# Scores of both head parities in one two-bank PSUM tile: one Exp and one bias multiply instead of two

## The chip, the cores and the metric

One Trainium2 chip, all 8 cores. Every core runs the same program on its own data, without talking to the others: one prompt sequence of 2048 frames and four sample sequences of 32 frames. The metric is the device time in microseconds of the slowest core.

## The reference: what is computed

One layer of a hybrid encoder on activations of width 1024. The input is RMS-normalised and projected by one matrix (1024 x 3072) into an LRU path with its gate and into q, k, v and an attention gate (each 512 wide: 8 heads of 64). The LRU path is a causal convolution of width 4, block-diagonal gates and a linear scan over positions. The attention path is

```
s  = einsum(q, k) * 64 ** -0.5 + bias[head, clip(rel)]
pr = softmax(s)
o  = einsum(pr, v)
```

with q and k RMS-normalised per head; each 64-frame chunk sees itself and the 8 chunks before it (band of 512). Both paths are multiplied by SiLU of their gates, concatenated, projected by a 1024 x 1024 matrix and added to the input; then a per-layer embedding, gated by a sigmoid of another 1024 x 1024 projection, is added. The sample sequences do the same with 512 cached keys and values each. Outputs: both results, the last keys and values, convolution rows and LRU states.

## The kernel before, in words

The program is written engine by engine through a small helper class `K`. `K.op` (line 92) issues one instruction on an engine and `K.grp` (line 101) a group of matmuls; both first call `_deps` (line 67), which makes the issuing engine wait for the last writer of each `Buf` that it reads, and for the last writer and all readers of each `Buf` that it writes. What decides about a wait is the `Buf` object, not the address: two slices that share a `Buf` wait for each other. Each engine executes its instructions in the order in which the program issues them. A `Ring` (line 137) hands out buffers in turn.

The work comes in five blocks (line 768): four of 512 prompt frames and one of the 128 sample frames (4 x 32). In each block: normalise and transpose (`front_a`, `front_b`), project q and k (`qk1`, `qk2`), v and the attention gate (`mm_tm`), the LRU input and gate (`xlgl`), the LRU itself (`ga_pair`, twice), then attention (`attn_block`, line 523, or `attn_sample`, line 630), then the output part (`back_a`, `back_a2`, `back_b`). A block's attention has no other work beside it: `attn_block` is called with empty lists of LRU work (line 834), and only the tail of the second `ga_pair` on DVE overlaps its first items.

Heads are split by parity: even heads lie in partitions 0 to 63 of the transposed q and k, odd heads in 64 to 127. `attn_block` makes a list of items; an item is one pair of 128 query frames (p, four in a block) and one tile of 128 key frames (kt, up to five). The items of one p are called a chunk here: block 0 has chunks of 1, 2, 3 and 4 items, blocks 1 to 3 have four chunks of 5 each; 70 items in all. An item has three parts:

- `QK(i)`, line 533: 4 matmuls for each parity (line 545), each parity into its own PSUM bank of 128 x 512 fp32.
- `EXP(i)`, line 549: for each parity an Exp on ACT from the bank to a bf16 tile PT (line 555), and on DVE a multiply of PT by EB, the exponential of the bias (line 557).
- `PV(i)`, line 560: for each parity 4 matmuls (line 566) with PT as weights and the values (with a column of ones) as moving data, accumulated over the chunk in one bank per parity.

After the last item of a chunk `EPI(p)` (line 570) divides on DVE by the sums, parity by parity (lines 518 and 519), and multiplies by the gate (line 575); `TR(p)` (line 577) transposes the result on PE (line 580) and copies it on ACT (line 582) to mixT. The order of the program is written out by hand in the loop at line 589:

```
for i in range(n):
    QK(i + 1)
    EXP(i)
    PV(i)
    TR(pending)
    EPI(p)        # after the last item of a chunk
```

So PE runs QK(i+1), PV(i), QK(i+2), PV(i+1) and so on. The score banks are a ring of two pairs, and the PT tiles a ring of four, two items each. QK(i+2) writes the banks that EXP(i) read.

`attn_sample(s)` transposes the cached keys, computes all scores of one sample, and then (loop at line 666), for each parity: Exp of the cached part (line 669) into PT, Exp of the new part (line 670) into PTn, five multiplies on DVE (lines 673 and 677), and a group of 20 small matmuls (lines 684 and 686), issued at line 688. The two parities have their own PT tile and `Buf`. The next sample's keys and values are loaded by DMAs on the queue of POOL (lines 612 to 628). After that come the epilogue, a transpose and a copy to mixT (line 696).

PSUM has seven banks of 512 fp32 columns and one of 1024 bf16 columns for transposes (line 248). `mmr` is the ring of five banks for the projections and the LRU, `pvb` the two PV banks, `scpr` the two score pairs, made of banks of `mmr`, and `mm2` the ring of all seven for the output part (line 250).

Of the kernel before, what the change touches and what calls it, by code (L numbers as in the profile page):

```python
# [147 lines left out]
def build_nc(STAGE=99):  # L148
# [21 lines left out]
    with ExitStack() as es:  # L170
        k = K(nc, es)
        pe, act, dve, pool, sp, pq = k.pe, k.act, k.dve, k.pool, k.sp, k.pq
# [17 lines left out]
        EB = k.sb("EB", [128, 8, 640], BF16)  # L190
# [4 lines left out]
        B_EB = Buf("EB")  # L195
# [25 lines left out]
        vaug = k.sb("vaug", [128, 8, 8, 65], BF16); B_v = [Buf() for _ in range(8)]  # L221
        gas = k.sb("gas", [128, 4, 512], BF16); B_gas = [Buf() for _ in range(4)]
        gass = gas[0:32, :, :]; B_gass = B_gas
        PTr = Ring([(k.sb("PT%d" % i, [128, 512], BF16), Buf()) for i in range(4)])
        PTnr = Ring([(k.sb("PTn%d" % i, [128, 128], BF16), Buf()) for i in range(2)])
        rden = k.sb("rden", [128, 8], F32); B_rden = Buf()
        o32, B_o32 = T1r.items[0]
# [17 lines left out]
        FsbB = gater.items[1][0][0:8, 0:384]; B_FB = gater.items[1][1]  # L245
        B_zd = Buf("zd")

        banks = [(k.ps("bank%d" % i, [128, 512], F32), Buf("bank%d" % i)) for i in range(7)]
        trb = (k.ps("ptr", [128, 1024], BF16), Buf("banktr"))
        mmr = Ring([banks[0], banks[1], banks[4], banks[5], banks[6]]); gabr = mmr; pvb = [banks[2], banks[3]]; scpr = Ring([(banks[4], banks[5]), (banks[6], banks[1])]); mm2 = Ring(banks[0:7])  # L250

        def x_src(tile):
            return xp[tile * 128:(tile + 1) * 128, :] if tile < 16 else xs
# [269 lines left out]
        def attn_block(blk, ga1s, ga2s):  # L523
            items = []
            for p in range(4):
                P = 4 * blk + p
                kts = [kt for kt in range(5) if P - 4 + kt >= 0]
                for kt in kts:
                    items.append((p, kt, kt == kts[0], kt == kts[-1]))
            st = {}  # L530
            oms = {}

            def QK(i):
                p, kt, first, last = items[i]
                P = 4 * blk + p
                g0 = 128 * (P - 4 + kt)
                kb = g0 // 512; slot = kb % 2; col = slot * 512 + g0 % 512
                vt = (g0 // 128) % 8
                scp = scpr.get()
                pts = [PTr.get(), PTr.get()]  # L540
                st[i] = (scp, pts, vt)
                for par in range(2):
                    psc, Bsc = scp[par]
                    hb = par * 64
                    k.grp([lambda e, a=a: e.matmul(psc[:, a * 128:(a + 1) * 128], lhsT=kT[hb:hb + 64, a, col:col + 128],  # L545
                                                   rhs=qnT[hb:hb + 64, a, p * 128:(p + 1) * 128], start=True, stop=True) for a in range(4)],
                          reads=B_kT[slot] + B_qnT, writes=[Bsc])

            def EXP(i):
                p, kt, first, last = items[i]  # L550
                scp, pts, vt = st[i]
                for par in range(2):
                    psc, Bsc = scp[par]
                    pt, Bpt = pts[par]
                    k.op(act, lambda e: e.activation(out=pt[:], in_=psc[:], func=AF.Exp, scale=0.125), reads=[Bsc], writes=[Bpt])  # L555
                    ebv = EB[:].rearrange("p (a b) m -> p a b m", b=2)[:, :, par, 512 - 128 * kt:640 - 128 * kt]
                    k.op(dve, lambda e: e.tensor_tensor(out=pt[:].rearrange("p (h q) -> p h q", h=4), in0=pt[:].rearrange("p (h q) -> p h q", h=4),  # L557
                                                        in1=ebv, op=ALU.mult), reads=[Bpt, B_EB], writes=[Bpt])

            def PV(i):  # L560
                p, kt, first, last = items[i]
                scp, pts, vt = st.pop(i)
                for par in range(2):
                    pt, Bpt = pts[par]
                    ppv, Bpv = pvb[par]
                    k.grp([lambda e, a=a: e.matmul(ppv[:, a * 65:(a + 1) * 65], lhsT=pt[:, a * 128:(a + 1) * 128], rhs=vaug[:, vt, 2 * a + par, :],  # L566
                                                   start=(first and a == 0), stop=last, skip_group_check=True) for a in range(4)],
                          reads=[Bpt, B_v[vt]], writes=[Bpv])

            def EPI(p):  # L570
                om, Bom = omr.get()
# [58 lines left out]
        def attn_sample(s):  # L630
# [35 lines left out]
            for par in range(2):  # L666
                psc, Bsc = scp[par]; psn, Bsn = scn[par]
# [247 lines left out]
```

How the kernel before makes its waits and increments, by code:

```python
    def _deps(self, eng, reads, writes):  # L67
        deps = []
        for b in reads:
            if b.w is not None:
                deps.append(b.w)
        for b in writes:
            if b.w is not None:
                deps.append(b.w)
            deps.extend(b.r)
        for (sem, val) in deps:
            if sem is eng.sem:
                if eng.kind == "pe":
                    continue
            if eng.waited.get(id(sem), 0) >= val:
                continue
            eng.h.wait_ge(sem, val)
            eng.waited[id(sem)] = val
# [8 lines left out]
    def op(self, eng, fn, reads=(), writes=()):  # L92
        self._deps(eng, reads, writes)
        inst = fn(eng.h)
        eng.cnt += 1
        inst.then_inc(eng.sem, 1)
        tok = (eng.sem, eng.cnt)
        self._mark(tok, reads, writes)
        return tok
# [1 line left out]
    def grp(self, fns, reads=(), writes=()):  # L101
        eng = self.pe
        self._deps(eng, reads, writes)
        inst = None
        for fn in fns:
            inst = fn(eng.h)
        eng.cnt += 1
        inst.then_inc(eng.sem, 1)
        tok = (eng.sem, eng.cnt)
        self._mark(tok, reads, writes)
        return tok
# [16 lines left out]
    def finish(self):  # L128
        last = {}
        for (sem, val) in self.out_toks:
            if last.get(id(sem), (None, 0))[1] < val:
                last[id(sem)] = (sem, val)
        for (sem, val) in last.values():
            self.sp.h.wait_ge(sem, val)
```

## Time and profile before

| | |
|---|---|
| median of 2 runs | 1101.18 us (1101.13 to 1101.23) |
| the profiled execution, its own time | 1103.1 us |
| its span on the slowest core (core 3) | 1102.1 us |
| spans of the eight cores | 1092.7 to 1102.1 us |
| mean granted TensorE clock of the cores | 0.734 to 0.744 of full speed |
| busy: PE, weight loads, DVE, ACT, POOL | 574.3, 289.4, 309.1, 490.3, 101.7 us |

The profile is of one execution, so terms worked out from it belong to 1103.1 us; the median is 1.9 us lower. PE is TensorE, DVE is VectorE, ACT is ScalarE, POOL is GpSimd, SP is the queue of SyncE. "L555" is line 555. In a group the tile written stands left of the arrow and the tiles read right of it. In a timeline, neighbouring instructions of one kind are merged: the start in us, the time from the first's start to the last's end, engine, line, operation, tiles, shapes and count; a bracket says how long the engine was idle before and who released it.

### The profile page before, as it was taken

To read this page: it belongs to the slowest core of one execution; us is meant where nothing else is said; L and a number is where in the kernel's file an instruction comes from. 1 tells how busy PE (TensorE), PEld (TensorE's weight loads), DVE (VectorE), ACT (ScalarE), POOL (GpSimd) and SP (SyncE) were. 2 spreads that over 40 slices of the span, in tenths; PEclk is the share of its full clock that TensorE was granted. 3 is DMA by queue.
4 is the path that set the end of the run, shared out by engine and by line. 5 is a ranking of instruction groups with operands and counts; after the bars stand their busy time and mean duration, and the time that the engine had idled before them with its cause. 6 is when DMAs were issued, how large, how long until landed. Compare 5 with 4: busy or idle time off the path is not lost.

```text
span 1102.1 us, 11957 instructions; the slowest of 8 cores (1092.7 to 1102.1 us)
## 1 busy us (share of the span) xinstructions
PE 574.3 (52%) x3666; PEld 289.4 (26%) x3666; DVE 309.1 (28%) x634; ACT 490.3 (44%) x785; POOL 101.7 (9%) x137
## 2 busy tenths in 40 slices
PE   0013791056646915665588166746872666472344
PEld 0001340032322403332233043312331433242331
DVE  0110203243222036432210454312215532113321
ACT  0022547334445475443555653345555534346322
POOL 5300000001300000013000000210100012101110
PEclk9999895558958955688689556786995568666556
DMA  9998100501140000012300000130020042104450
GB/s 162 142 167 139 30 1 12 151 1 41 41 157 1 1 0 2 1 42 79 119 1 1 0 1 1 51 107 20 31 105 0 1 44 62 57 11 63 39 47 21
DMA packets 62725, 53.75 MB, mean 49 GB/s; under 512 B 45576, under 2 KB 52240, under 8 KB 62608
## 3 DMA queue, kind: packets, MB, share of 16 engines
q0 software_dynamic: 48800, 16.58, 14.6%
q1 hardware_dynamic: 13864, 36.42, 10.1%
q8 instruction: 31, 0.51, 0.2%
q14 instruction: 30, 0.25, 0.1%
HBM read 57.80 MB, written 14.72 MB: 66 GB/s over the span
## 4 chain that ended last, share of the span: by engine, by line
PE 41%; ACT 19%; DVE 14%; issue 11%; DMA 10%; SPq 1%; DVEq 1%; POOL 1%; ACTq 0%; POOLq 0%
PE bank L356 9%; PE bank L755 8%; PE bank L393 7%; PE bank L725 5%; DMA xt<-xp 3%; DMA zd<-zd 3%; PE bank L566 3%; DVE hs L501 2%; ACT PT L555 2%; PE bank L545 2%; ACT xn L730 2%; DVE PT L557 2%; ACT T L373 2%; ACT hnT L744 2%; ACT T L374 1%
## 5 line engine op out<-in xcount | busy, mean ns | idle before, releaser
L356 PE MATMUL bank<-mixT,w_in_sb 128*128 128x512 bf16 (+1 forms) x640 | 140.8, 381 | 17.5 <-DVE qnT L377 11.0
L566 PE MATMUL bank<-vaug,PT 128*128 128x65 bf16 x560 | 49.2, 238 | 117.3 <-DVE PT L557 113.8
L349 PE MATMUL ptr<-ident,xn 128*128 128x128 bf16 x136 | 17.2, 307 | 158.3 <-DVE xn L343 78.0
L763 POOL TENSOR_TENSOR xt<-xt,gate 128x512 f32<-128x512 f32 x34 | 43.0, 1264 | 566.2 <-DVE gate L762 342.8
L755 PE MATMUL bank<-w_pg_sb,hnT 128*128 128x512 bf16 x272 | 89.1, 486 | 0.0
L555 ACT ACTIVATE PT<-bank 128x512 bf16<-128x512 f32 x140 | 74.3, 602 | 29.1 <-PE bank L545 28.6
L356 PEld LDWEIGHTS bank<-mixT,w_in_sb 128*128 128x128 bf16 x640 | 63.2, 108 | 87.1 <-issue 38.2
L393 PE MATMUL bank<-w_in_sb,mixT 128*128 128x512 bf16 (+1 forms) x296 | 74.2, 417 | 10.8 <-DVE kT L387 7.0
L557 DVE TENSOR_TENSOR PT<-PT,EB 128x512 bf16<-128x512 bf16 x140 | 57.5, 424 | 66.9 <-ACT PT L555 44.9
L725 PE MATMUL bank<-w_out_sb,mixT 128*128 128x512 bf16 x272 | 70.4, 421 | 0.5 <-ACT mixT L696 0.5
L566 PEld LDWEIGHTS bank<-vaug,PT 128*128 128x128 bf16 x560 | 33.7, 120 | 138.1 <-issue 136.6
L349 PEld LDWEIGHTS ptr<-ident,xn 128*128 128x128 bf16 x136 | 13.2, 138 | 163.0 <-issue 163.0
L762 DVE TENSOR_TENSOR gate<-bank,gate 128x512 f32<-128x512 f32 x34 | 23.5, 691 | 99.5 <-ACT gate L761 99.5
L730 ACT ACTIVATE xn<-xt 128x1024 bf16<-128x1024 f32 x17 | 18.0, 1058 | 75.0 <-DVE xt L727 75.0
L545 PE MATMUL bank<-qnT,kT 64*128 64x128 bf16 x560 | 45.2, 304 | 7.4 <-ACT T L487 4.8
L480 PE MATMUL bank<-xcb,wab_sb 128*128 128x512 bf16 (+1 forms) x20 | 8.8, 442 | 73.6 <-DVE xcb L474 70.9
L393 PEld LDWEIGHTS bank<-w_in_sb,mixT 128*128 128x128 bf16 (+1 forms) x296 | 30.7, 105 | 53.6 <-issue 25.4
L338 ACT ACTIVATE xn<-xt 128x1024 bf16<-128x1024 f32 x17 | 17.9, 1052 | 59.1 <-DMA xt<-xp 51.6
L755 PEld LDWEIGHTS bank<-w_pg_sb,hnT 128*128 128x128 bf16 x272 | 32.2, 121 | 45.6 <-issue 30.6
L725 PEld LDWEIGHTS bank<-w_out_sb,mixT 128*128 128x128 bf16 x272 | 29.0, 107 | 38.7 <-issue 13.4
L364 ACT ACTIVATE xcb<-bank 128x512 bf16<-128x512 f32 (+1 forms) x40 | 21.3, 532 | 37.2 <-PE bank L356 37.0
L377 DVE SCALAR_TENSOR_TENSOR qnT<-bank,qkg_sb,T 128x512 bf16<-128x512 f32 (+1 forms) x20 | 13.4, 671 | 83.0 <-ACT T L374 80.6
(146 smaller groups left out, 879.3 us busy)
## 6 DMA issues: line engine op xcount, KB each, us to landing
xt<-xp SPq DMA_DIRECT2D x32, 512.0 KB, 4.3
yp<-xt SPq DMA_DIRECT2D x16, 512.0 KB, 3.0
w_in_sb<-w_in POOLq DMA_DIRECT2D x24, 256.0 KB, 34.7
w_out_sb<-w_out POOLq DMA_DIRECT2D x1, 2048.0 KB, 67.5
w_pg_sb<-w_pg POOLq DMA_DIRECT2D x1, 2048.0 KB, 75.0
vaug<-cv POOLq DMA_DIRECT2D x16, 128.0 KB, 7.5
gate<-zd SPq DMA_DIRECT2D x8, 160.0 KB, 2.5
T<-zd SPq DMA_DIRECT2D x8, 160.0 KB, 2.4
```

The lines of the kernel that those rows point to most:

```text
L349: k.grp([lambda e, c=c: e.transpose(out=tp[:, c * 128:(c + 1) * 128], in_=xn[:, c * 128:(c + 1) * 128], identity=ident[:]) for c in range(8)],
L356: k.grp([lambda e, kc=kc: e.matmul(pt[:, 0:N], lhsT=w_in_sb[:, kc, f * 128:(f + 1) * 128], rhs=xnT[:, kc, 0:N], start=(kc == 0), stop=(kc ...
L393: k.grp([lambda e, kc=kc: e.matmul(pt[0:M, :], lhsT=xnT[:, kc, M0:M0 + M], rhs=w_in_sb[:, kc, col0:col0 + 512], start=(kc == 0), stop=(kc ...
L545: k.grp([lambda e, a=a: e.matmul(psc[:, a * 128:(a + 1) * 128], lhsT=kT[hb:hb + 64, a, col:col + 128], rhs=qnT[hb:hb + 64, a, p * 128:(p + ...
L555: k.op(act, lambda e: e.activation(out=pt[:], in_=psc[:], func=AF.Exp, scale=0.125), reads=[Bsc], writes=[Bpt])
L557: k.op(dve, lambda e: e.tensor_tensor(out=pt[:].rearrange("p (h q) -> p h q", h=4), in0=pt[:].rearrange("p (h q) -> p h q", h=4), in1=ebv, ...
L566: k.grp([lambda e, a=a: e.matmul(ppv[:, a * 65:(a + 1) * 65], lhsT=pt[:, a * 128:(a + 1) * 128], rhs=vaug[:, vt, 2 * a + par, :], start=(f ...
L725: k.grp([lambda e, kc=kc, n=n: e.matmul(pt[:], lhsT=mixT[:, kc, jl * 128:(jl + 1) * 128], rhs=w_out_sb[:, kc, n * 512:(n + 1) * 512], star ...
L730: k.op(act, lambda e: e.activation(out=hn[:], in_=xt[:], func=AF.Square, accum_out=pssq[:, tile:tile + 1]), reads=[Bx, B_c2], writes=[Bhn, ...
L755: k.grp([lambda e, kc=kc, n=n: e.matmul(pg_[:], lhsT=hnT[:, kc, :], rhs=w_pg_sb[:, kc, n * 512:(n + 1) * 512], start=(kc == 0), stop=(kc = ...
L762: k.op(dve, lambda e: e.tensor_tensor(out=gt[:], in0=pe_[:], in1=gt[:], op=ALU.mult), reads=[Be, Bgt], writes=[Bgt])
L763: k.op(pool, lambda e, n=n: e.tensor_tensor(out=xt[:, n * 512:(n + 1) * 512], in0=xt[:, n * 512:(n + 1) * 512], in1=gt[:], op=ALU.add), re ...
```

## The change

The two parities of an item get one two-bank score tile of 1024 fp32 columns (scA or scB), and one PT tile of 1024 columns with one `Buf`; the PT ring has two of these instead of four halves. `EXP(i)` issues one Exp over 1024 columns and one multiply over 1024 columns. `PV(i)` takes its weights from the two halves of the tile. In `attn_sample` the two parities get the two halves of one PT tile, and thereby the same `Buf` `BP_`; its instructions stay as they are. The PSUM banks are renamed, and the order in the rings `mmr` and `mm2` changes.

```diff
-        PTr = Ring([(k.sb("PT%d" % i, [128, 512], BF16), Buf()) for i in range(4)])
+        PTr = Ring([(k.sb("PT%d" % i, [128, 1024], BF16), Buf()) for i in range(2)])
...
-        banks = [(k.ps("bank%d" % i, [128, 512], F32), Buf("bank%d" % i)) for i in range(7)]
+        b0 = (k.ps("bank0", [128, 512], F32), Buf("bank0"))
         trb = (k.ps("ptr", [128, 1024], BF16), Buf("banktr"))
-        mmr = Ring([banks[0], banks[1], banks[4], banks[5], banks[6]]); gabr = mmr; pvb = [banks[2], banks[3]]; scpr = Ring([(banks[4], banks[5]), (banks[6], banks[1])]); mm2 = Ring(banks[0:7])
+        pvb = [(k.ps("pv%d" % i, [128, 512], F32), Buf("pv%d" % i)) for i in range(2)]
+        scA = k.ps("scA", [128, 1024], F32); scB = k.ps("scB", [128, 1024], F32)
+        hA = [(scA[:, 0:512], Buf("Alo")), (scA[:, 512:1024], Buf("Ahi"))]
+        hB = [(scB[:, 0:512], Buf("Blo")), (scB[:, 512:1024], Buf("Bhi"))]
+        mmr = Ring([b0, hA[0], hA[1], hB[0], hB[1]]); gabr = mmr
+        scpr = Ring([(hA[0], hA[1], scA), (hB[0], hB[1], scB)])
+        mm2 = Ring([b0, pvb[0], pvb[1], hA[0], hA[1], hB[0], hB[1]])
...
-                pts = [PTr.get(), PTr.get()]
+                pts = PTr.get()
...
-                scp, pts, vt = st[i]
-                for par in range(2):
-                    psc, Bsc = scp[par]
-                    pt, Bpt = pts[par]
-                    k.op(act, lambda e: e.activation(out=pt[:], in_=psc[:], func=AF.Exp, scale=0.125), reads=[Bsc], writes=[Bpt])
-                    ebv = EB[:].rearrange("p (a b) m -> p a b m", b=2)[:, :, par, 512 - 128 * kt:640 - 128 * kt]
-                    k.op(dve, lambda e: e.tensor_tensor(out=pt[:].rearrange("p (h q) -> p h q", h=4), in0=pt[:].rearrange("p (h q) -> p h q", h=4),
-                                                        in1=ebv, op=ALU.mult), reads=[Bpt, B_EB], writes=[Bpt])
+                scp, (pt, Bpt), vt = st[i]
+                k.op(act, lambda e: e.activation(out=pt[:], in_=scp[2][:], func=AF.Exp, scale=0.125), reads=[scp[0][1], scp[1][1]], writes=[Bpt])
+                ebv = EB[:].rearrange("p (a b) m -> p b a m", b=2)[:, :, :, 512 - 128 * kt:640 - 128 * kt]
+                k.op(dve, lambda e: e.tensor_tensor(out=pt[:].rearrange("p (b a q) -> p b a q", b=2, a=4), in0=pt[:].rearrange("p (b a q) -> p b a q", b=2, a=4),
+                                                    in1=ebv, op=ALU.mult), reads=[Bpt, B_EB], writes=[Bpt])
...
-                    pt, Bpt = pts[par]
                     ppv, Bpv = pvb[par]
-                    k.grp([lambda e, a=a: e.matmul(ppv[:, a * 65:(a + 1) * 65], lhsT=pt[:, a * 128:(a + 1) * 128], rhs=vaug[:, vt, 2 * a + par, :],
+                    k.grp([lambda e, a=a: e.matmul(ppv[:, a * 65:(a + 1) * 65], lhsT=pt[:, (par * 4 + a) * 128:(par * 4 + a + 1) * 128], rhs=vaug[:, vt, 2 * a + par, :],
...
             scp = scpr.get(); scn = scpr.get()
-            pts = [PTr.get(), PTr.get()]
+            P_, BP_ = PTr.get()
+            pts = [(P_[:, 0:512], BP_), (P_[:, 512:1024], BP_)]
```

## Rows read from the trace of the kernel before

**Rows 1.** Windows view: stage; busy time (instructions) per engine, TensorE clock, DMA, GB/s.

```profile
412.00:459.00 47.00, 25.22 (x321) 17.48 (x322) 29.54 (x69) 24.23 (x45) 0.00 (x0) 0.50 0.01 1
1024.00:1074.00 50.00, 21.37 (x385) 18.69 (x386) 15.32 (x60) 14.47 (x28) 9.87 (x12) 0.50 0.52 47
```

**Rows 2.** Page, section 5: costliest groups; count, busy, mean, idle before, releaser.

```profile
L566 PE MATMUL bank<-vaug,PT 128*128 128x65 bf16 x560 | 49.2, 238 | 117.3 <-DVE PT L557 113.8
...
L555 ACT ACTIVATE PT<-bank 128x512 bf16<-128x512 f32 x140 | 74.3, 602 | 29.1 <-PE bank L545 28.6
...
L557 DVE TENSOR_TENSOR PT<-PT,EB 128x512 bf16<-128x512 bf16 x140 | 57.5, 424 | 66.9 <-ACT PT L555 44.9
```

**Rows 3.** Timeline of ACT, block 1: start, duration, line, count, idle before.

```profile
439.88 2.06 ACT L555 ACTIVATE PT<-bank 128x512 bf16<-128x512 f32 x4
442.70 2.19 ACT L555 ACTIVATE PT<-bank 128x512 bf16<-128x512 f32 x4 [0.76 <-PE bank L545]
445.53 1.09 ACT L555 ACTIVATE PT<-bank 128x512 bf16<-128x512 f32 x2 [0.63 <-PE bank L545]
...
450.37 2.06 ACT L555 ACTIVATE PT<-bank 128x512 bf16<-128x512 f32 x4
```

**Rows 4.** Timeline of DVE, the same stretch.

```profile
440.57 1.90 DVE L557 TENSOR_TENSOR PT<-PT,EB 128x512 bf16<-128x512 bf16 x4 [2.24 <-ACT PT L555]
...
445.83 0.18 DVE L518 RECIPROCAL rden<-bank 128x4 f32<-128x4 f32 x1 [0.41 <-PE bank L566]
...
448.07 0.75 DVE L557 TENSOR_TENSOR PT<-PT,EB 128x512 bf16<-128x512 bf16 x2
```

**Rows 5.** Timeline of PE, the same stretch.

```profile
441.14 0.87 PE L566 MATMUL bank<-vaug,PT 128*128 128x65 bf16 x8 [1.31 <-DVE PT L557]
441.95 0.62 PE L545 MATMUL bank<-qnT,kT 64*128 64x128 bf16 x8
442.50 0.62 PE L566 MATMUL bank<-vaug,PT 128*128 128x65 bf16 x8
443.05 0.62 PE L545 MATMUL bank<-qnT,kT 64*128 64x128 bf16 x8
...
448.63 0.71 PE L566 MATMUL bank<-vaug,PT 128*128 128x65 bf16 x8 [2.14 <-DVE PT L557]
449.16 0.61 PE L580 MATMUL ptr<-ident,om 128*128 128x128 bf16 x4
```

**Rows 6.** Groups by line: other widths of the same engines.

```profile
L351 ACT ACTIVATE mixT<-ptr 128x1024 bf16<-128x1024 bf16 x17 | 17.4, 1021 | 16.1 <-PE ptr L349 16.1
...
L673 DVE TENSOR_TENSOR PT<-PT,EB 128x128 bf16<-128x128 bf16 x32 | 7.2, 224 | 30.9 <-ACT PT L669 28.0 <-DVE PT L673 0.5
...
L497 DVE TENSOR_TENSOR T<-T,xc 128x512 f32<-128x512 f32 (+1 forms) x20 | 12.2, 608 | 27.8 <-ACT T L487 27.8
```

**Rows 7.** Timelines of ACT and DVE, a three-item and a block's first chunk.

```profile
227.65 2.06 ACT L555 ACTIVATE PT<-bank 128x512 bf16<-128x512 f32 x4
...
230.78 0.18 DVE L518 RECIPROCAL rden<-bank 128x4 f32<-128x4 f32 x1 [0.54 <-PE bank L566]
...
420.27 2.19 ACT L555 ACTIVATE PT<-bank 128x512 bf16<-128x512 f32 x4 [4.73 <-PE bank L545]
...
424.85 0.18 DVE L518 RECIPROCAL rden<-bank 128x4 f32<-128x4 f32 x1
```

**Rows 8.** Timelines of ACT, DVE and PE, second sample: one pass.

```profile
1040.50 0.60 ACT L669 ACTIVATE PT<-bank 128x512 bf16<-128x512 f32 x1
...
1041.82 1.21 DVE L673 TENSOR_TENSOR PT<-PT,EB 128x128 bf16<-128x128 bf16 x4
...
1043.84 0.17 DVE L518 RECIPROCAL rden<-bank 32x4 f32<-32x4 f32 x1 [0.68 <-PE bank L686]
...
1045.01 0.17 DVE L518 RECIPROCAL rden<-bank 32x4 f32<-32x4 f32 x1 [0.48 <-PE bank L686]
...
1043.54 0.41 PE L684 MATMUL bank<-vaug,PT 128*32 128x65 bf16 x4
```

More of the change, by code:

```diff
@@ L550, in EXP @@
                 p, kt, first, last = items[i]
-                scp, pts, vt = st[i]
-                for par in range(2):
-                    psc, Bsc = scp[par]
-                    pt, Bpt = pts[par]
-                    k.op(act, lambda e: e.activation(out=pt[:], in_=psc[:], func=AF.Exp, scale=0.125), reads=[Bsc], writes=[Bpt])
-                    ebv = EB[:].rearrange("p (a b) m -> p a b m", b=2)[:, :, par, 512 - 128 * kt:640 - 128 * kt]
-                    k.op(dve, lambda e: e.tensor_tensor(out=pt[:].rearrange("p (h q) -> p h q", h=4), in0=pt[:].rearrange("p (h q) -> p h q", h=4),
-                                                        in1=ebv, op=ALU.mult), reads=[Bpt, B_EB], writes=[Bpt])
+                scp, (pt, Bpt), vt = st[i]
[3 more added lines that the diff above has]
+                                                    in1=ebv, op=ALU.mult), reads=[Bpt, B_EB], writes=[Bpt])
             def PV(i):
                 p, kt, first, last = items[i]
-                scp, pts, vt = st.pop(i)
+                scp, (pt, Bpt), vt = st.pop(i)
                 for par in range(2):
-                    pt, Bpt = pts[par]
                     ppv, Bpv = pvb[par]
-                    k.grp([lambda e, a=a: e.matmul(ppv[:, a * 65:(a + 1) * 65], lhsT=pt[:, a * 128:(a + 1) * 128], rhs=vaug[:, vt, 2 * a + par, :],
+                    k.grp([lambda e, a=a: e.matmul(ppv[:, a * 65:(a + 1) * 65], lhsT=pt[:, (par * 4 + a) * 128:(par * 4 + a + 1) * 128], rhs=vaug[:, vt, 2 * a + par, :],
                                                    start=(first and a == 0), stop=last, skip_group_check=True) for a in range(4)],
```

## The prediction

> **What bounds the kernel now.** I read the windows view of the attention stages first, then the costliest groups, then the three engines' timelines of one chunk.
>
> No engine is full in a prompt block's attention. In the 47 us of block 1, PE's matmuls are busy 25.22 us, DVE 29.54 (the tail of the LRU among it), ACT 24.23, and no transfer counts; TensorE's granted clock is 0.50, the 1.2 GHz level, so a PE that is a little less busy has no higher level to lose there [rows 1]. The groups say who waits for whom: PE sat idle 113.8 us before PV for the bias multiply of DVE, DVE 44.9 us before the multiply for Exp, ACT 28.6 us before Exp for QK [rows 2]. That is a ring of waits. The timelines show its length. Exps of two items start at 439.88, the next two at 442.70, the following at 445.53: 2.82 us for two items [rows 3], of which four Exps take 2.06 to 2.19 and ACT then idles 0.63 to 0.76 for QK. The order of the program fixes the ring: Exp(i), multiply(i), PV(i), QK(i+2), Exp(i+2), since PE takes QK(i+2) only behind PV(i). A chunk of five items and its epilogue take 450.37 - 439.88 = 10.49 us. So the question is how long the ring gets, and not how busy ACT and DVE are.
>
> **The links of the ring, before.** Start of Exp(i) is 0. The odd half ends at 2.06/2 = 1.03 to 2.19/2 = 1.09; the first multiply starts 440.57 - 439.88 = 0.69 behind its Exp of 0.60, so a handover ACT to DVE is 0.07 to 0.09 [rows 3, 4]. Four multiplies take 1.90 with a multiply of 0.42, so they start 0.49 apart, and the odd one of item i ends at 0.69 + 0.49 + 0.43 = 1.61. PV of the even half has begun by then: 441.14, 1.26 behind Exp [rows 5]. QK(i+2) starts at 441.95 (2.07) and Exp(i+2) at 442.70, 0.75 behind it. Sum 2.82.
>
> **The links after.** Exp over 1024 columns: ACT's nearest row of this width out of PSUM is 1.02 us [rows 6]; I take 1.03, with 1.02 and the 1.09 of two halves as ends. The multiply: 128 columns take 224 ns [rows 6], 512 take 424 [rows 2], so a column costs 200/384 = 0.52 ns and 1024 columns 0.69 us; the pattern has one more loop but the same runs of 128. Ends: 0.60 (a little under) and 1.22, if it fell to the pace of the 32-bit multiply, 608 ns for 512 columns [rows 6], twice that. Handover to PE: 0.12 to 0.14, because the odd multiply before ended near 441.49 and its PV began about 0.12 later. Eight PV matmuls with all data there take 443.05 - 442.50 = 0.55 until QK starts [rows 5]. QK to Exp stays 0.75: both parities' eight QK matmuls take 0.62 together, so waiting for both halves costs nothing. The ring is now 1.03 + 0.07 + 0.69 + 0.12 + 0.55 + 0.75 = **3.21 us for two items, 0.39 more than 2.82**. The gain of instructions is real (an Exp of 1.03 for two of 0.60), but it lies on engines that idle in the ring; lost is the overlap of the even half's multiply and PV with the odd half's Exp and multiply.
>
> **A chunk of five.** Walk from the Exp of its second item (0), the Exp of the first being done ahead as now. Exps of items 1 and 2 at 0 and 0.94; multiply 1 ends 1.79, PV1 at 1.91, QK3 2.46, Exp3 3.21. Multiply 2 ends 2.73, but PE is free only at 2.46 + 0.55 = 3.01: PV2 3.01, QK4 3.56, Exp4 4.31. Multiply 3 ends 5.00, PV3 5.12, QK of the next chunk 5.67; multiply 4 ends 6.10, PV4 when PE is free, 6.22; the first reciprocal of the epilogue follows a PV's start by 0.50: 6.73. Before it came at 445.83 - 439.88 = 5.95 [rows 4]: **+0.78**. The epilogue is the same 448.07 - 445.83 = 2.24. Behind it stands the next item's multiply, then PV, then TR: before 449.16 - 448.07 = 1.09 [rows 4, 5], after 0.69 + 0.12 + 0.55 = 1.36: **+0.27**. From TR to the next Exps nothing changes.
>
> **The four chunks of blocks 1 to 3.** The first chunk has its first two items done ahead, and no QK of a later item stands before its last PV that would hide the even half's lead: before 424.85 - 420.27 = 4.58 from Exp to reciprocal [rows 7], after 3.21 + 1.79 + 0.12 + 0.51 = 5.63, +1.05; the block's first multiply, PV and QK behind the LRU's DVE tail are again the link of +0.27 at most, of which I take 0.15, since there four multiplies wait together and run closer. The last chunk has no QK behind either, so I give it +1.05, and no next item. A block: 0.15 + 1.05 + 0.27 + 2 x (0.78 + 0.27) + 1.05 = 4.6; three blocks **+13.9**. Block 0, chunks of 1, 2, 3 and 4 items: the three-item chunk takes 230.78 - 227.65 = 3.13 now [rows 7] and 3.01 + 0.51 = 3.52 after, +0.39; the same walk gives +0.27, +0.67 and +1.05 for 1, 2 and 4 items; with three boundaries of 0.27, **+3.2**. Prompt attention: +17.1.
>
> **The samples.** The instructions stay, but the two halves of PT now share a Buf, and Exp of the odd parity writes it: it must wait for PV of the even parity, which reads it. Before, the odd Exp began at 1040.50 and its multiplies at 1041.82, beside the even ones; the even PV was done when its reciprocal began, 1043.84, and the odd PV followed at 1043.54 at once, its reciprocal at 1045.01 [rows 8]. After: odd Exp 1043.84, multiplies from 0.69 later, 1044.53; four take 1.21 and the fifth about 0.14 more, to 1045.9; PV after 0.14 and a second wait, 1046.05; **+2.5 us a sample, four samples +10.0**. Queued behind that Exp on ACT is the odd PTn Exp, behind the multiplies on DVE both halves of the epilogue, so nothing fills the gap. The loads of values wait for the odd PV and shift with it; the window moves little data per us and ACT is busy 14.47 of its 50 us [rows 1], so no other work is late. Least: 1.5 a sample, should the even PV release the tile earlier than its reciprocal shows; most 2.8.
>
> **At no cost:** bank names and ring order. The banks of QK(0) were last read by Sigmoids that stand ahead of Exp(0) on ACT anyway; the first output matmuls start behind the last TR on PE, when all score banks are free.
>
> **Sum.** 17.1 + 10.0 = 27. The profiled execution would go from 1103.1 to about 1130; from the median of 1101.2 it is **1128 us**, +2.5%.
>
> **The rivals.**
>
> *A. Fewer instructions win (faster).* If ACT or DVE were the limit in the stage, 70 items would each save 2 x 0.602 - 1.03 = 0.17 us of ACT (12 us) or 2 x 0.424 - 0.69 = 0.16 of DVE: 1101 - 12 = 1089. It decides from the point where ACT has no idle left between QK and Exp; now 0.63 to 0.76 us of each 2.82 [rows 3], and after, two Exps fill 2.0 of 3.2. For it speaks only that the busiest stretches of ACT are back to back. Chance 0.08. The Trainium skill speaks for this one: "VectorE: DVE Perf Modes", section on the TRN2 errata, has a fixed cost per VectorE and ScalarE instruction, paid once by a large tile and by each of many small ones, and "ScalarE: Activation LUTs" (What ACT_TABLE_LOAD costs) puts it at 186 ns for an ACTIVATE with immediates, of which 93 overlap back to back; by it 70 Exps fewer are an estimated 6.5 to 13 us. The trace agrees on the price; it disagrees that the price lies on the path.
>
> *B. Only the shared Buf costs.* If the merged pair runs at the pace of the two halves, the prompt part is even: where both halves wait together, two multiplies already take 0.75 against 0.69 [rows 4], and halves of Exp 1.09 against 1.03. Then +10: 1111. Or the reverse, the sample part hidden and the prompt part paid: 1118. Against both: PV begins before the odd multiply has ended, and nothing stands beside a sample. Chance 0.20 together.
>
> *C. The three-level pattern loses DVE's pace.* 1.22 for 0.69, +0.53 for each multiply on the path: three in a chunk of five (36), seven in block 0: +23, 1151. The innermost run, the type and the operation are those of now. Chance 0.10.
>
> **How the numbers follow.** Forecast 0.62, A 0.08, B 0.20, C 0.10. A measurement tells about 2% (22 us) from no change. Slower by over 2%: 0.62 + 0.10 = 0.72; within: 0.20; faster: 0.08. The forecast's own range is from the samples at 1.5 and a chunk's walk 0.3 short (-10) to 2.8 and one more wait of 0.06 per Exp (+7): 1118 to 1135. To hold 8 in 10 I reach to B's 1111 below and some way towards C: 1111 to 1140.
>
> **What would show it.** Right: Exp and multiply 70 times each, near 1.03 and 0.69; Exps of the inner items 3.2 us per two, with ACT idle over 1 us before them; 11.5 us a chunk instead of 10.49; PE's idle before PV still from the multiply and longer; in a sample, ACT waiting for PE's PV before the second Exp, and 2.5 us more from a sample's odd Exp to its last reciprocal than the 4.5 between 1040.50 and 1045.01. Less busy time of ACT and DVE with a longer span. Wrong: inner Exps still 2.8 us per two items; an unchanged sample; a multiply over 1 us; a changed time outside attention.

## The result, and the profile after

The changed kernel takes 1129.45 us, the median of 11 runs (1127.68 to 1165.0), against 1101.98 us of the kernel before, the median of 10 (1100.78 to 1110.32). The 1165.0 is a run in which the cores of one die show a lower granted clock (0.69), a state that the kernel before has too, and ratios are taken from runs without it. The ratio is 1.0245 with a 95% interval of 1.0218 to 1.0271: 27.5 us slower by the medians. Predicted were 1128 us, 27 us over the kernel before. The profiled execution took 1127.8 us, its span 1126.8 us on core 0; it lies 24.7 us over that of the kernel before, where 27 were predicted. The mean granted TensorE clock of the cores is 0.730 to 0.740, and was 0.734 to 0.744.

The costliest groups of the page of the changed kernel:

```profile
L568 PE MATMUL pv<-vaug,PT 128*128 128x65 bf16 x560 | 42.2, 241 | 142.3 <-DVE PT L560 142.3
...
L560 DVE TENSOR_TENSOR PT<-PT,EB 128x1024 bf16<-128x1024 bf16 x70 | 48.1, 690 | 89.4 <-ACT PT L558 70.3
...
L558 ACT ACTIVATE PT<-scA 128x1024 bf16<-128x1024 f32 x35 | 35.8, 1023 | 32.0 <-PE scA L551 30.8
...
L558 ACT ACTIVATE PT<-scB 128x1024 bf16<-128x1024 f32 x35 | 35.9, 1024 | 10.6 <-PE scB L551 9.8
```

There are 70 Exps of 1.02 us and 70 multiplies of 0.69 us in the place of 140 and 140 [rows 2]. The busy time of Exp went down from 74.3 to 71.7 us and that of the multiplies from 57.5 to 48.1. What went up is idle time: PE before PV from 117.3 to 142.3 us, DVE before the multiply from 66.9 to 89.4, ACT before Exp from 29.1 to 42.6. Less work and longer waits for one another: that is what the ring of waits of the prediction would show.

The same chunk as in [rows 3] (the third of block 1), the timeline of ACT after:

```profile
445.44 1.02 ACT L558 ACTIVATE PT<-scB 128x1024 bf16<-128x1024 f32 x1
...
448.74 1.02 ACT L558 ACTIVATE PT<-scB 128x1024 bf16<-128x1024 f32 x1 [1.37 <-PE scB L551]
...
452.05 1.02 ACT L558 ACTIVATE PT<-scB 128x1024 bf16<-128x1024 f32 x1 [1.18 <-PE scB L551]
...
456.99 1.02 ACT L558 ACTIVATE PT<-scA 128x1024 bf16<-128x1024 f32 x1
```

DVE, as in [rows 4]:

```profile
446.56 0.69 DVE L560 TENSOR_TENSOR PT<-PT,EB 128x1024 bf16<-128x1024 bf16 x1 [2.88 <-ACT PT L558]
...
452.30 0.18 DVE L524 RECIPROCAL rden<-pv 128x4 f32<-128x4 f32 x1 [0.63 <-PE pv L568]
...
454.54 0.68 DVE L560 TENSOR_TENSOR PT<-PT,EB 128x1024 bf16<-128x1024 bf16 x1
```

and PE, as in [rows 5]:

```profile
447.40 0.60 PE L568 MATMUL pv<-vaug,PT 128*128 128x65 bf16 x8 [2.00 <-DVE PT L560]
447.93 0.62 PE L551 MATMUL scB<-qnT,kT 64*128 64x128 bf16 x8
...
455.37 0.60 PE L568 MATMUL pv<-vaug,PT 128*128 128x65 bf16 x8 [2.41 <-DVE PT L560]
455.78 0.62 PE L582 MATMUL ptr<-ident,om 128*128 128x128 bf16 x4
```

Two inner items (from the Exp of one item to that of the item two later in the same chunk) now take 448.74 - 445.44 = 3.30 and 452.05 - 448.74 = 3.31 us instead of 2.82; ACT idles 1.37 and 1.18 us before them instead of 0.76 and 0.63. The links can be read one by one: Exp at 445.44, multiply 1.12 later, PV at 447.40 (0.15 behind the multiply's end at 447.25), QK at 447.93 (0.53), the next Exp at 448.74 (0.81). PV has only one start now: no matmul of the even half runs while the odd half is multiplied. A whole chunk is 456.99 - 445.44 = 11.55 us instead of 10.49. (So do the second and third chunks of blocks 1 to 3 on every core, but for one: the second of block 1 takes 11.83. What holds it up was not looked for.) At its end the first reciprocal comes at 452.30, 6.86 behind the Exp (5.95 before), the epilogue is the same 2.24 us to 454.54, and the transpose follows 1.24 behind the multiply instead of 1.09.

The second sample, ACT:

```profile
1058.17 0.60 ACT L672 ACTIVATE PT<-scA 128x512 bf16<-128x512 f32 x1 [0.93 <-PE scB L666]
...
1062.15 0.60 ACT L672 ACTIVATE PT<-scA 128x512 bf16<-128x512 f32 x1 [3.21 <-PE pv L689]
```

and DVE, as in [rows 8]:

```profile
1062.85 1.21 DVE L676 TENSOR_TENSOR PT<-PT,EB 128x128 bf16<-128x128 bf16 x4 [2.62 <-ACT PT L672]
...
1064.11 0.16 DVE L524 RECIPROCAL rden<-pv 32x4 f32<-32x4 f32 x1
...
1065.78 0.17 DVE L524 RECIPROCAL rden<-pv 32x4 f32<-32x4 f32 x1 [0.99 <-PE pv L689]
```

The odd Exp starts 3.98 us behind the even one, released by the PV of the even half; before, it started at 1040.50, 0.65 behind the even one. ACT idles 3.21 us for it and DVE 2.62, and the two reciprocals are 1.67 us apart. From one sample to the next it takes 15.5 to 15.8 us; before it took 13.0 to 13.4.

How much each part costs can be read from the two traces. The attention of block 1 goes from its first multiply to the copy of its last chunk, before and after:

```profile
418.30 1.42 DVE L557 TENSOR_TENSOR PT<-PT,EB 128x512 bf16<-128x512 bf16 x4
...
459.20 0.60 ACT L582 ACTIVATE mixT<-ptr 128x512 bf16<-128x512 bf16 x1 [3.82 <-PE ptr L580]
```

```profile
420.99 1.28 DVE L560 TENSOR_TENSOR PT<-PT,EB 128x1024 bf16<-128x1024 bf16 x2
...
467.00 0.60 ACT L584 ACTIVATE mixT<-ptr 128x512 bf16<-128x512 bf16 x1 [4.58 <-PE ptr L582]
```

That is 40.9 and 46.0 us. Read the same way, blocks 0 to 3 take 27.3, 40.9, 40.9 and 41.2 us before, and 30.7, 46.0, 45.7 and 45.7 after: **+17.9 us**. From the first sample's first Exp to the last sample's last reciprocal it is 44.5 us (1026.84 to 1071.37) before and 54.4 (1042.58 to 1097.01) after: **+9.9 us**. All eight cores give the same within 0.05 us for a block and 0.2 for the samples. Together they make 27.8 us; that the two profiled executions differ by only 24.7 lies outside attention, where the cores of one execution already differ by several us (their spans before are 1092.7 to 1102.1).

### The profile page after: what moved, and what is told of

Its sections match the earlier page's. It is cut to its first block, busy times and chain, and to the rows that moved or that the text cites. A ratio compares the mean times of both kernels' runs of the same rounds, so it can differ in the third digit from the quotient of the medians.

```text
span 1126.8 us, 11556 instructions; the slowest of 8 cores (1117.7 to 1126.8 us)
## 1 busy us (share of the span) xinstructions
PE 565.6 (50%) x3666; PEld 287.2 (25%) x3666; DVE 299.9 (27%) x564; ACT 485.9 (43%) x715; POOL 101.6 (9%) x137
## 4 chain that ended last, share of the span: by engine, by line
PE 40%; ACT 21%; DVE 14%; issue 11%; DMA 10%; SPq 1%; POOL 1%; DVEq 1%; ACTq 0%; POOLq 0%
PE scB L362 4%; DMA xt<-xp 3%; ACT PT L558 3%; PE scA L362 3%; DMA zd<-zd 3%; PE scA L399 3%; DVE PT L560 3%; PE pv L568 2%; PE scB L399 2%; PE scB L758 2%; PE pv L758 2%; PE bank L362 2%; PE scA L758 2%; ACT xn L733 2%; ACT T L379 2%
## 5 line engine op out<-in xcount | busy, mean ns | idle before, releaser
L568 PE MATMUL pv<-vaug,PT 128*128 128x65 bf16 x560 | 42.2, 241 | 142.3 <-DVE PT L560 142.3
L568 PEld LDWEIGHTS pv<-vaug,PT 128*128 128x128 bf16 x560 | 32.5, 126 | 157.6 <-issue 157.6
L560 DVE TENSOR_TENSOR PT<-PT,EB 128x1024 bf16<-128x1024 bf16 x70 | 48.1, 690 | 89.4 <-ACT PT L558 70.3
L362 PE MATMUL scB<-mixT,w_in_sb 128*128 128x512 bf16 (+1 forms) x264 | 59.0, 379 | 7.0 <-DVE qnT L383 4.5
L362 PE MATMUL scA<-mixT,w_in_sb 128*128 128x512 bf16 (+1 forms) x240 | 52.3, 369 | 3.5 <-DVE qnT L383 2.3
L733 ACT ACTIVATE xn<-xt 128x1024 bf16<-128x1024 f32 x17 | 18.0, 1057 | 74.3 <-DVE xt L730 74.3
L558 ACT ACTIVATE PT<-scA 128x1024 bf16<-128x1024 f32 x35 | 35.8, 1023 | 32.0 <-PE scA L551 30.8
L344 ACT ACTIVATE xn<-xt 128x1024 bf16<-128x1024 f32 x17 | 17.9, 1050 | 58.9 <-DMA xt<-xp 51.3
L558 ACT ACTIVATE PT<-scB 128x1024 bf16<-128x1024 f32 x35 | 35.9, 1024 | 10.6 <-PE scB L551 9.8
L362 PE MATMUL bank<-mixT,w_in_sb 128*128 128x512 bf16 (+1 forms) x136 | 32.7, 391 | 6.9 <-DVE qnT L383 4.2
L399 PE MATMUL scA<-w_in_sb,mixT 128*128 128x512 bf16 (+1 forms) x120 | 33.0, 435 | 3.7 <-DVE kT L393 2.3
L399 PE MATMUL scB<-w_in_sb,mixT 128*128 128x512 bf16 (+1 forms) x112 | 28.5, 411 | 4.7 <-DVE T L389 2.3
```

What stands on the lines that cost most here:

```text
L344: k.op(act, lambda e: e.activation(out=xn[:], in_=xt[:], func=AF.Square, accum_out=ssq[:, tile:tile + 1]), reads=[Bx, B_c2], writes=[Bxn, ...
L362: k.grp([lambda e, kc=kc: e.matmul(pt[:, 0:N], lhsT=w_in_sb[:, kc, f * 128:(f + 1) * 128], rhs=xnT[:, kc, 0:N], start=(kc == 0), stop=(kc ...
L399: k.grp([lambda e, kc=kc: e.matmul(pt[0:M, :], lhsT=xnT[:, kc, M0:M0 + M], rhs=w_in_sb[:, kc, col0:col0 + 512], start=(kc == 0), stop=(kc ...
L558: k.op(act, lambda e: e.activation(out=pt[:], in_=scp[2][:], func=AF.Exp, scale=0.125), reads=[scp[0][1], scp[1][1]], writes=[Bpt])
L733: k.op(act, lambda e: e.activation(out=hn[:], in_=xt[:], func=AF.Square, accum_out=pssq[:, tile:tile + 1]), reads=[Bx, B_c2], writes=[Bhn, ...
```

## The experiments

Each was compared with runs of the kernel before on the same chip; "chunk" is the time of five items, in block 1, from one copy or transpose to the next.

**e1: only the samples' Bufs apart.** The changed kernel, with a Buf for each half of PT. In the prompt blocks nothing changes, since the merged instructions write both.

```diff
-        PTr = Ring([(k.sb("PT%d" % i, [128, 1024], BF16), Buf()) for i in range(2)])
+        PTr = Ring([(k.sb("PT%d" % i, [128, 1024], BF16), (Buf(), Buf())) for i in range(2)])
...
-            pts = [(P_[:, 0:512], BP_), (P_[:, 512:1024], BP_)]
+            pts = [(P_[:, 0:512], BP_[0]), (P_[:, 512:1024], BP_[1])]
```

> The changed kernel with one Buf for each half of the PT tile (the merged Exp and multiply write both), so that in a sample the odd Exp no longer waits for the even PV. Theory (shared Buf costs 2.5 us a sample, the ring the rest): about 10 us under the changed kernel, 1119; chunk of five still 11.5 us, time between two samples 13.0 to 13.4 instead of 15.5. Rival (the whole loss is in the merged pair, the sample wait lies beside something else): unchanged, 1129.

Ratio to the kernel before 1.0151 (1.0076 to 1.0226). The timeline of ACT, a prompt stretch and a sample:

```profile
447.49 1.02 ACT L558 ACTIVATE PT<-scB 128x1024 bf16<-128x1024 f32 x1
...
450.79 1.02 ACT L558 ACTIVATE PT<-scB 128x1024 bf16<-128x1024 f32 x1 [1.37 <-PE scB L551]
...
1059.09 0.60 ACT L672 ACTIVATE PT<-scA 128x512 bf16<-128x512 f32 x1 [0.93 <-PE scB L666]
...
1059.74 0.60 ACT L672 ACTIVATE PT<-scA 128x512 bf16<-128x512 f32 x1
```

Inner items still take 3.30 us per two, and the two Exps of a sample are 0.65 us apart again instead of 3.98; samples follow each other at 13.0 us. So about 1.5%, 17 us, is the prompt part; the interval of the ratio allows 8 to 25 us. The trace is sharper: its blocks take 30.7, 46.0, 45.7 and 45.7 us as in the changed kernel, its samples together 44.2 to 44.4, as in the kernel before.

**e2: only the samples' Bufs shared.** The kernel before, both PT tiles of a sample under one Buf.

```diff
             pts = [PTr.get(), PTr.get()]
+            Bs_ = pts[0][1]
+            Bs_.r += pts[1][1].r + ([pts[1][1].w] if pts[1][1].w else [])
+            pts = [(pts[0][0], Bs_), (pts[1][0], Bs_)]
```

> The kernel before, with one Buf for the two PT tiles of a sample and nothing else changed. Theory: 10 us over the kernel before, 1112; samples 15.5 us apart, chunks of five 10.49 us as before. Rival (samples hide it): 1102.

Ratio 1.0104 (1.0024 to 1.0185), some 11 us (3 to 20). ACT's timeline:

```profile
442.48 2.06 ACT L555 ACTIVATE PT<-bank 128x512 bf16<-128x512 f32 x4
445.30 2.19 ACT L555 ACTIVATE PT<-bank 128x512 bf16<-128x512 f32 x4 [0.76 <-PE bank L545]
...
1044.79 0.60 ACT L672 ACTIVATE PT<-bank 128x512 bf16<-128x512 f32 x1 [0.93 <-PE bank L666]
...
1048.76 0.60 ACT L672 ACTIVATE PT<-bank 128x512 bf16<-128x512 f32 x1 [3.21 <-PE bank L689]
...
1060.25 0.60 ACT L672 ACTIVATE PT<-bank 128x512 bf16<-128x512 f32 x1 [0.93 <-PE bank L666]
```

Inner items at 2.82 us per two, the odd Exp 3.97 us behind the even one, and the next sample 1060.25 - 1044.79 = 15.46 us later. The two parts alone, 1.5% and 1.0%, add up to about the 2.45% of both. Their intervals are wide, but the traces show the same spacings as the changed kernel's: here the blocks take 27.3, 40.9, 40.9 and 41.2 us as before, and the samples 54.4 as in the changed kernel. The wait that the shared Buf adds is 2.5 us in each of the four samples, and nothing hides it.

**e3: the new tiles and banks, all in halves.** e1 with Exp and multiply split again.

> The changed kernel's tiles, banks and rings, a Buf for each half, but Exp and multiply in two halves again. Theory (names, banks and ring order cost nothing): as the kernel before, 1102, chunk 10.49, samples 13.0 apart. Rival (one two-bank tile or the new ring order costs something): over 1107.

The profiled execution took 1105.56 us, beside a median of 1106.37 of the kernel before on that chip (its only other run, 1133.4 us, is of the kind left out above). Its chunk is 10.49, its samples are 13.0 to 13.4 us apart and its blocks take 27.3, 40.9, 40.9 and 41.1 us, as before. Bank names, the two-bank tiles and the order of the rings cost nothing that the trace shows.

**e4: Exp merged, multiply in halves.** Against e1:

```diff
-                ebv = EB[:].rearrange("p (a b) m -> p b a m", b=2)[:, :, :, 512 - 128 * kt:640 - 128 * kt]
...
+                for par in range(2):
+                    ebv = EB[:].rearrange("p (a b) m -> p a b m", b=2)[:, :, par, 512 - 128 * kt:640 - 128 * kt]
+                    pth = pt[:, par * 512:(par + 1) * 512].rearrange("p (h q) -> p h q", h=4)
+                    k.op(dve, lambda e: e.tensor_tensor(out=pth, in0=pth, in1=ebv, op=ALU.mult), reads=[Bpt[par], B_EB], writes=[Bpt[par]])
```

> A Buf for each half; one Exp over 1024 columns, two multiplies of 512. Theory (the loss is the lost overlap, most of it at the multiply, which now must end before any PV): two inner items take 1.03 + 0.07 + 0.77 + 0.12 + 0.31 + 0.75 = 3.05 us instead of 3.21, the link over a chunk's end is back to 1.09 and a chunk of five takes about 10.95; in all some 8 us over the kernel before, 1110. Rival (the Exp over two banks is what costs): as with both merged, chunk 11.5, 1119.

ACT's timeline:

```profile
444.09 1.02 ACT L558 ACTIVATE PT<-scB 128x1024 bf16<-128x1024 f32 x1
...
447.30 1.02 ACT L558 ACTIVATE PT<-scB 128x1024 bf16<-128x1024 f32 x1 [1.28 <-PE scB L551]
...
450.52 1.02 ACT L558 ACTIVATE PT<-scB 128x1024 bf16<-128x1024 f32 x1 [1.08 <-PE scB L551]
454.74 0.60 ACT L585 ACTIVATE mixT<-ptr 128x512 bf16<-128x512 bf16 x1 [3.21 <-PE ptr L583]
```

3.21 and 3.22 us per two items; from the copy at 443.60 to that at 454.74 the chunk takes 11.14. (The one time, 1125.0 us, says little; the chunk does.) The theory said 3.05 and 10.95, the rival 11.5: it lies between. In the inner items, splitting the multiply gives back only 0.09 us of the 0.49 that the ring had grown; over a chunk it gives back 0.41 of 1.06: the first reciprocal comes 6.61 us behind the Exp instead of 6.86, and the transposes 1.09 behind the multiply instead of 1.24. My sum missed that a merged Exp begins later behind its QK: 0.87 us here (446.43 to 447.30) instead of 0.75.

**e5: Exp in halves, multiply merged.** The counterpart, against e1.

```diff
-                k.op(act, lambda e: e.activation(out=pt[:], in_=scp[2][:], func=AF.Exp, scale=0.125), reads=[scp[0][1], scp[1][1]], writes=list(Bpt))
+                for par in range(2):
+                    k.op(act, lambda e, par=par: e.activation(out=pt[:, par * 512:(par + 1) * 512], in_=scp[par][0][:], func=AF.Exp, scale=0.125), reads=[scp[par][1]], writes=[Bpt[par]])
```

> A Buf for each half; two Exps of 512 columns, one multiply of 1024. The run with the parts the other way round had two inner items in 3.22 us (both merged 3.31, none merged 2.82) and a chunk of 11.15. Theory (the loss is one overlap, between the two halves, and either merge alone takes most of it): 1.09 + 0.07 + 0.69 + 0.15 + 0.53 + 0.75 = 3.28 us for two items, chunk 11.4 to 11.5, about 1117. Rival (each merge has its own price and they add, so the multiply's is 3.31 - 3.22 = 0.09): 2.91 us, chunk 10.9, about 1108.

ACT's timeline, and one QK of PE's:

```profile
446.50 1.08 ACT L559 ACTIVATE PT<-scB 128x512 bf16<-128x512 f32 x2
...
449.80 1.09 ACT L559 ACTIVATE PT<-scB 128x512 bf16<-128x512 f32 x2 [1.24 <-PE scB L551]
...
457.61 0.60 ACT L585 ACTIVATE mixT<-ptr 128x512 bf16<-128x512 bf16 x1 [3.41 <-PE ptr L583]
```

```profile
449.05 0.62 PE L551 MATMUL scB<-qnT,kT 64*128 64x128 bf16 x8
```

3.30 us per two items, and 3.32 for the two that follow, a chunk of 11.61 (from the copy at 446.00), and 1121.3 us in its one run (1102.4 the kernel before). The theory said 3.28, 11.4 to 11.5 and 1117, the rival 2.91, 10.9 and 1108: the rival falls. So the prices do not add: for two inner items, none merged 2.82, Exp alone 3.22, multiply alone 3.31, both 3.31; for a chunk 10.49, 11.14, 11.61 and 11.55. What is paid for in the inner items is one thing, the overlap of the even half's way through DVE and PE with the odd half's, and either merge destroys most of it. Over a chunk the merged multiply alone takes all of the loss, and the merged Exp alone 0.65 of the 1.06 us. The halves' Exp starts 0.75 behind QK (449.05 to 449.80), as before, where the merged one takes 0.81; in turn its 1.02 is a little shorter than the 1.09 of two. Whether the 0.06 come from waiting for both QK groups or from the wider instruction, no run separates.

**e7: QK ahead of PV, in halves.** The kernel before, with the order of PE's work turned and two more PT halves.

```diff
+        PTr = Ring(PTr.items + xcbr.items)
...
             QK(0)
+            if n > 1:
+                QK(1)
...
-                if i + 1 < n:
-                    QK(i + 1)
                 EXP(i)
+                if i + 2 < n:
+                    QK(i + 2)
                 PV(i)
```

> The kernel before (halves), with QK(i+2) issued on PE ahead of PV(i) instead of behind it, and two more PT halves (the xcb tiles, idle in attention). Nothing is removed. Theory (the stage is bound by the ring Exp, multiply, PV, QK, not by busy engines): multiply and PV leave the ring, inner items follow each other at ACT's pace, 1.0 to 1.1 us instead of 1.41; a chunk of five takes about 9.3 instead of 10.49, the epilogue staying in line; 14 us under the kernel before, ratio 0.987. Rival (ACT, DVE or PE is the bound): no change, ratio 1.00.

Ratio 0.9898 (0.9879 to 0.9918). ACT's timeline over a chunk:

```profile
425.56 0.60 ACT L583 ACTIVATE mixT<-ptr 128x512 bf16<-128x512 bf16 x1 [4.11 <-PE ptr L581]
426.05 1.08 ACT L556 ACTIVATE PT<-bank 128x512 bf16<-128x512 f32 x2
427.01 1.11 ACT L556 ACTIVATE xcb<-bank 128x512 bf16<-128x512 f32 x2
427.96 2.23 ACT L556 ACTIVATE PT<-bank 128x512 bf16<-128x512 f32 x4
430.21 1.08 ACT L556 ACTIVATE xcb<-bank 128x512 bf16<-128x512 f32 x2
435.56 0.60 ACT L583 ACTIVATE mixT<-ptr 128x512 bf16<-128x512 bf16 x1 [4.26 <-PE ptr L581]
```

and the last PV of the chunk on PE:

```profile
431.11 0.42 PE L567 MATMUL bank<-vaug,PT 128*128 128x65 bf16 x8
```

The ten Exps of five items run without a gap from 426.05 to 431.3: two items take 427.96 - 426.05 = 1.91 us instead of 2.82. No work was taken away (two PT halves were added, which the new order needs), so the limit of the inner items was the order. The chunk, 435.56 - 425.56 = 10.0 us, gained only 0.5 and not the 1.2 that I expected, and the ratio was expected at 0.987. PE has now become the longer way: its first QK waits for Exp, the first PV stands behind that QK, and from 426.79 to 431.9 PE works through QKs and PVs without a gap, so that the last PV and the epilogue behind it come later than I had counted; ACT idles 4.26 us for the copy behind the transpose. Some 0.1 of the 0.5 us, by an estimate from two chunks, is not the order's: the granted clock had risen when this last PV ran, and its eight matmuls took 0.42 us instead of 0.62. In the next chunk, where the last PV took 0.52, the chunk is 10.09 us. A block's last chunk fell from 9.36 to 8.48.

**e6: the same order, merged.** As e1, with QK early and a third PT tile (the LRU's hs tile, idle but for the first items of a block).

> The merged kernel with a Buf for each sample half (e1), QK(i+2) issued ahead of PV(i), three PT tiles; the transpose where it was. Its counterpart with halves took 10.03 us a chunk and 0.990 of the kernel before. Theory (out of the ring a merge costs only at the end of a chunk, where the last multiply and PV are whole again: about 0.7 before the epilogue and 0.15 behind): chunk 10.4 to 10.9 against 11.55 in the old order, time near the kernel before, ratio 0.995 to 1.005. Rival (the merge still loses in every item): chunk over 11.1, ratio over 1.01.

Ratio 1.0007 (0.9980 to 1.0035). The transposes on PE:

```profile
426.89 0.62 PE L583 MATMUL ptr<-ident,om 128*128 128x128 bf16 x4
...
437.34 0.61 PE L583 MATMUL ptr<-ident,om 128*128 128x128 bf16 x4
```

Chunk 10.45, against 11.55 in the old order and 10.03 with halves in the same order. In the old order the merges cost 1.06 us a chunk, in this one 0.42: with PV and multiply out of the ring, over half of the price is gone from the inner chunks. The whole time says less: 1.1%, some 12 us, still lie between this run and the one with halves. A block's last chunk takes 9.43 against 8.48, so that 1.75 us a block lie between its first copy and its last. The third tile is one that DVE uses to the end of the LRU: in block 1 the second Exp, at 417.64, waits 3.99 us for DVE's last product of the LRU. But from the first multiply of that block to its first copy it takes 10.1 us here and 9.4 in e7, so this can add 0.7 us a block at most.

**e10: QK early and the transpose two items later, in halves.**

```diff
-            pending = None
+            pending = []
...
+                while pending and pending[0][1] + 2 <= i:
+                    TR(pending.pop(0)[0])
                 PV(i)
...
-                    pending = items[i][0]
+                    pending.append((items[i][0], i))
```

> As the last, and the transpose of a finished chunk (TR, with its copy on ACT) issued two items later, so that Exp need not wait for the epilogue. Theory: ACT runs ahead through the epilogue and only DVE's work stays in line: five pairs of multiplies at 0.75 and an epilogue of 2.24 are 6.0 us, PE's 5 x 1.1 + 0.5 also 6.0; chunk 6.5 to 8 us instead of 10.49; 30 to 45 us under the kernel before, ratio 0.96 to 0.97. Rival (the epilogue's wait on PV keeps everything in line): as the run without it, 9.3.

Ratio 0.9862 (0.9846 to 0.9879), 1087.0 us. From copy to copy on ACT:

```profile
431.39 0.60 ACT L583 ACTIVATE mixT<-ptr 128x512 bf16<-128x512 bf16 x1 [3.93 <-PE ptr L581]
...
441.05 0.60 ACT L583 ACTIVATE mixT<-ptr 128x512 bf16<-128x512 bf16 x1 [3.93 <-PE ptr L581]
```

9.66 us a chunk. A gain, but far from the 6.5 to 8 that I expected from the engines' busy times, and the ratio is not the 0.96 to 0.97; the rival's 9.3, with the epilogue in line, is nearer. ACT still idles 3.93 us for the copy: on PE the transpose still stands behind the next item's PV, and that PV (439.15, after 2.14 us idle) waits for the multiply that stands behind the epilogue on DVE.

**e11: the same, merged.**

> The same order with Exp and multiply merged (two score tiles of two banks, three PT tiles of 1024 columns, sample halves with a Buf each). Theory (merging loses only where the overlap of the halves lies in the ring; where engines are the bound it costs no more and saves 0.06 of DVE and 0.05 of ACT an item): within 0.5 us a chunk of the run with halves, some 5 us over or under it. Rival (merged is slower as such): 1.0 us a chunk and 15 us over the run with halves, as in the old order.

Ratio 0.9932 (0.9914 to 0.9950), 1095.1 us. The transposes:

```profile
427.22 0.61 PE L583 MATMUL ptr<-ident,om 128*128 128x128 bf16 x4
...
437.23 0.61 PE L583 MATMUL ptr<-ident,om 128*128 128x128 bf16 x4
```

Chunk 10.01, 0.34 over its counterpart with halves, inside the 0.5 expected; in all 8 us over it, more than the 5 expected.

**e12: the transpose three items later, in halves.** One number changed in e10.

> The run with halves, early QK and late transpose, with the transpose three items behind its chunk instead of two. There ACT idles 3.9 us a chunk for the copy behind the transpose, with the Exp of the fourth item queued behind it. Theory (the copy's place in ACT's order holds up Exp): one more Exp runs during the epilogue, chunk 8.5 to 9.1 instead of 9.67, ratio 0.974 to 0.982. Rival (the epilogue and DVE's order hold it): 9.67, ratio 0.986.

Ratio 0.9841 (0.9823 to 0.9859), 1086.0 us, the fastest of all, though its interval touches that of e10. The transposes on PE:

```profile
425.33 0.61 PE L581 MATMUL ptr<-ident,om 128*128 128x128 bf16 x4
...
434.56 0.61 PE L581 MATMUL ptr<-ident,om 128*128 128x128 bf16 x4
...
444.23 0.61 PE L581 MATMUL ptr<-ident,om 128*128 128x128 bf16 x4
...
450.73 0.58 PE L581 MATMUL ptr<-ident,om 128*128 128x128 bf16 x4 [2.19 <-DVE om L576]
```

9.23, 9.67 and 6.50 us: the inner chunks are not the 8.5 to 9.1 expected, and the ratio is the rival's 0.986 sooner than 0.974 to 0.982. Of nine chunk times in blocks 1 to 3 only two of the six inner ones are under 9.67 (9.2 to 9.3); what is steady is a block's last chunk, 6.5 instead of 7.4 in e10. By the program's order Exp may run one item further ahead, but ACT still waits 3.7 to 3.9 us for the copy, whose transpose stands behind one more PV. With three items' worth of PT halves the next Exp would have to wait for PV behind the epilogue in any case; whether more PT tiles or a cheaper epilogue would go further was not tried.

## Why the prediction was right, step by step

- **The bound.** That a ring of waits and not a busy engine bounds the stage is shown twice: Exp and multiply got cheaper and the kernel slower, and e7 got faster with all the work kept. Rival A, the saving of instructions, fails: the saving is there (2.6 us of ACT and 9.4 us of DVE, where it reckoned 12 and 11, because two neighbouring Exps already overlap), and is worth nothing in the ring. The rule behind that rival (the Trainium skill, "ScalarE: Activation LUTs", What ACT_TABLE_LOAD costs: 186 ns fixed, 93 of it overlapped back to back) holds as a price: two halves end 1.09 us after they start, the merged one 1.02, so 0.07 us are saved where the page gives 0.09.
- **The links.** Exp 1.02 (1.03 taken), multiply 0.69 (0.69), PV until QK 0.53 (0.55). All three hand-overs were a little short: ACT to DVE 0.10 (0.07), DVE to PE 0.15 (0.12) and QK to Exp 0.81 (0.75). I had written that waiting for both halves costs nothing; the merged Exp starts 0.06 later. Sum 3.30 instead of 3.21.
- **A chunk.** 11.55 against 10.49 + 0.78 + 0.27 = 11.54. That this agrees to 0.01 is luck; inside it two errors met: the reciprocal came 0.13 later than the 6.73 worked out, and the link at the end took 1.24 instead of 1.36, because the transposes start 0.41 behind PV, not 0.55. A block's first and last chunk were put at +1.05 to the reciprocal; the first shows +1.18 (5.76 instead of 4.58), and the last is 1.18 us longer by its copies (10.51 instead of 9.33).
- **The prompt part.** +17.1 predicted; the traces show +17.9 (3.4 in block 0, then 5.1, 4.8 and 4.6, for 3.2 and three times 4.6), and e1 1.5%, about 17 us.
- **The samples.** +10.0 predicted; the traces of the changed kernel and of e2 show +9.9, 2.5 us a sample, and e2's ratio 1.0%, about 11 us. One sign was written down wrongly: "2.5 us more from a sample's odd Exp to its last reciprocal". The odd Exp itself moves back, and from it to the last reciprocal it is now 3.63 us (1062.15 to 1065.78), less than the 4.51 before; it is from the even Exp that the time grows, from 5.16 to 7.61.
- **At no cost.** Banks and ring order: e3 confirms it.
- **Rivals B and C.** Neither part was hidden. The three-level pattern runs at the old pace: 1024 columns in 690 ns, on the line through 224 and 424 ns [rows 2, 6].
- **The number.** The parts were 0.7 us short of the 27.8 that the traces show. That the medians agree with the forecast to 1.5 us is in part luck: the pair of profiled executions differs by 2.4 us less than the 27.1 of the sum, the pair of medians by 0.4 more.

What the prediction did not see is how the loss divides. It spoke of the overlap of multiply and PV with the odd half; e4 was laid out on the view that splitting the multiply gives most of it back, and for the inner items that fell: there each merge alone takes nearly all.

## What to carry to other kernels

Before merging two half-size instructions, ask what runs between them: if the first half's result is already on its way through other engines while the second half is worked on, the merge adds the second half's time to the ring, and the saved overhead lies where the engine idles. A dependency is on the object that is tracked: a tile that is shared only to save memory or for tidiness can serialise code that the change does not mention, as the sample part here (2.5 us each, over a third of the loss). And where the timelines show every engine idle in turn, look at the order in which an engine gets its work before taking work away: here a few reordered lines and spare buffers gave 1.0 to 1.6%, and brought the merged form, its samples mended, level with the kernel before.

## What was not expected of the hardware

The granted clock of TensorE in the prompt attention is 0.50, the 1.2 GHz level, in the kernel before [rows 1] and after. In the window from 412 to 448 us PE is busy 19.13 of 36 us before and 13.97 after, both with a clock of 0.50. In e7 the same window has a mean of 0.64 with PE busy 21.02 us: for a part of it the 2.4 GHz level was granted. Where that is, two narrower windows show:

```profile
427.00:431.00 4.00, 4.00 (x56) 2.89 (x53) 3.15 (x8) 3.97 (x9) 0.00 (x0) 0.50 0.02 4
431.20:434.50 3.30, 0.85 (x20) 0.63 (x20) 2.57 (x7) 0.10 (x1) 0.00 (x0) 1.00 0.00 0
```

The rise comes at the end of a stretch in which PE was busy without a gap, and most of the stretch at the full clock is PE's idle time before the multiply behind the epilogue. So little of it is used: the last PV of a chunk, 0.42 us instead of 0.62. The prediction's remark that there is no higher level to lose held for this change; in e7 a part of a chunk has that level. Other orders show it too: e10 has 24.09 us busy in the window from 412 to 448 and a mean of 0.55, e12 22.61 and 0.59, while e6 with 19.09 stays at 0.50.
